# Reordering the head of an eight-core encoder layer: weights, second norm and a third pair of banks

**Profile.** How to read it: one execution, slowest core, us unless ns; L and a number is a source line. 1 busy time by engine, 2 the same in 40 slices (tenths; PEclk the granted TensorE clock), 3 DMA queues, 4 the chain that set the end, 5 groups by cost and what they waited for, 6 DMA issues and landing times.

```text
span 2875.6 us, 49720 instructions; the slowest of 8 cores (2870.0 to 2875.6 us)
## 1 busy us (share of the span) xinstructions
PE 2817.0 (98%) x14332; PEld 1266.8 (44%) x14332; DVE 1569.7 (55%) x2589; ACT 1311.6 (46%) x2092; POOL 504.0 (18%) x479
## 2 busy tenths in 40 slices
PE   6999999999999999999999999999999999999998
PEld 2444454444444444444445444444444444444443
DVE  3446646654566656665563545566555355546455
ACT  3122366643766562343346664343335667433223
POOL 0012200332031331220020032221011123220001
PEclk9999999999999999999999999999999999999999
DMA  8973733365286667344442112634443221225442
GB/s 200 226 168 106 176 101 117 113 145 132 60 211 136 168 165 194 122 142 133 154 130 76 60 66 63 202 111 132 140 147 96 73 66 57 70 88 171 137 142 101
DMA packets 101485, 366.58 MB, mean 127 GB/s; under 512 B 11760, under 2 KB 11760, under 8 KB 100976
## 3 DMA queue, kind: packets, MB, share of 16 engines
q1 hardware_dynamic: 79360, 284.22, 30.2%
q0 software_dynamic: 21872, 79.18, 14.5%
HBM read 325.61 MB, written 91.75 MB: 145 GB/s over the span
## 4 chain that ended last, share of the span: by engine, by line
PE 88%; ACT 5%; issue 3%; DVE 1%; DMA 1%; POOL 0%; ACTq 0%; DVEq 0%; SPq 0%; POOLq 0%
PE ps L830 23%; PE ps L860 19%; PE ps L1033 7%; PE ps L1056 4%; PE ps L1072 3%; PE ps L1041 3%; PE ps L919 2%; PE ps L924 2%; PE ps L893 2%; PE ps L900 2%; PE ps L912 2%; PE ps L975 2%; PE ps L907 2%; PE ps L886 2%; PE ps L961 2%
## 5 line engine op out<-in xcount | busy, mean ns | idle before, releaser
L830 PE MATMUL ps<-sb_xn,sb_ring 128*128 128x512 bf16 x3008 | 682.7, 382 | 12.9 <-DMA sb_ring<-w 7.9
L860 PE MATMUL ps<-sb_act,sb_ring 128*128 128x512 bf16 x2532 | 566.6, 379 | 2.1 <-DVE sb_h L1521 2.1
L830 PEld LDWEIGHTS ps<-sb_xn,sb_ring 128*128 128x128 bf16 x3008 | 283.3, 98 | 369.6 <-issue 50.9
L1521 DVE SCALAR_TENSOR_TENSOR sb_h<-ps,sb_h 128x512 f32<-128x512 f32 x384 | 261.9, 689 | 271.9 <-PE ps L860 270.9
L860 PEld LDWEIGHTS ps<-sb_act,sb_ring 128*128 128x128 bf16 x2532 | 241.0, 98 | 299.0 <-issue 17.2
L675 POOL TENSOR_TENSOR sb_rstd<-sb_rstd,sb_P 128x512 f32<-128x512 f32 x144 | 188.9, 1322 | 670.3 <-ACT sb_P L1127 667.9
L1305 ACT ACTIVATE sb_P<-ps 128x1024 bf16<-128x1024 f32 (+1 forms) x208 | 207.4, 997 | 216.8 <-PE ps L975 209.9
L1033 PE MATMUL ps<-sb_xn,sb_ring 128*128 128x512 bf16 x1024 | 231.4, 379 | 0.0
L1364 DVE SCALAR_TENSOR_TENSOR sb_xn<-sb_h,sb_gains,sb_rstd 128x512 bf16<-128x512 f32 x256 | 183.3, 744 | 27.1 <-ACT sb_rstd L1140 27.1
L949 PE MATMUL ps<-sb_xn,sb_ring 128*128 128x512 bf16 x832 | 195.9, 379 | 0.0
L1602 DVE SCALAR_TENSOR_TENSOR sb_tt<-sb_th,ps 128x512 f32<-128x512 f32 x128 | 87.6, 687 | 156.2 <-PE ps L1041 131.0
(11 more groups left out here) (116 smaller groups left out, 3837.1 us busy)
## 6 DMA issues: line engine op xcount, KB each, us to landing
sb_ring<-wb SPq DMA_DIRECT2D x379, 512.0 KB, 3.8
wb<-sb_ring SPq DMA_DIRECT2D x143, 512.0 KB, 5.9
sb_ring<-w POOLq DMA_DIRECT2D x99, 512.0 KB, 9.0
out<-sb_h POOLq DMA_DIRECT2D x24, 512.0 KB, 3.4
sb_h<-x SPq DMA_DIRECT2D x16, 512.0 KB, 11.8
sb_h<-x POOLq DMA_DIRECT2D x16, 512.0 KB, 7.6
out<-sb_h POOLq DMA_DIRECT2D x16, 256.0 KB, 2.3
sb_ring<-p POOLq DMA_DIRECT2D x4, 512.0 KB, 5.7
```

The lines of the kernel that those rows point to most:

```text
L830: mm = pe.matmul(b, lhsT=r[:, e, k, :], rhs=xn[n % 2][:, k, slab(s)], start=(k == 0), stop=(k == 7))
L860: mm = pe.matmul(b, lhsT=r[:, m % 2, c, :], rhs=act_b[:, 2 * c + s, :], start=(c == 0), stop=(c == nch - 1), skip_group_check=(d < ahead))
L1521: dve.scalar_tensor_tensor(out=h[n % 2][:, m, slab(s)], in0=ps[banks[d % 4]], scalar=0.25 if plain else 0.5, in1=h[n % 2][:, m, slab(s)], ...
```

**Starting point.**

| | before |
|---|---|
| time, median of 3 | 2875.94 us |
| profiled execution: time, span | 2876.6 us, 2875.6 us |
| TensorE busy | 2817.0 us (98%) |
| VectorE busy | 1569.7 us (55%) |
| ScalarE busy | 1311.6 us (46%) |
| GpSimd busy | 504.0 us (18%) |
| gate and up matmuls, line 830, idle before | 12.9 us, 7.9 of it until weights landed |
| down matmuls, line 860, idle before | 2.1 us |

**Reference program.**

```python
def rms_norm(x, gain):
    y = xf * lax.rsqrt(jnp.mean(xf * xf, axis=-1, keepdims=True) + EPS)
    return y * gain

def swiglu_ffn(x, w_gu, w_down):
    g, u = jnp.split(x @ w_gu, 2, axis=-1)      # 1024 -> 2 x 2816
    return (jax.nn.silu(g) * u) @ w_down        # 2816 -> 1024

h = h + 0.5 * swiglu_ffn(rms_norm(h, ffn1_norm), ffn1_w_gu, ffn1_w_down)
# then: two attention branches on rms_norm(h), gated and merged, W_out,
h = h + 0.5 * swiglu_ffn(rms_norm(h, ffn2_norm), ffn2_w_gu, ffn2_w_down)
h = h + sigmoid(rms_norm(h) @ W_pg) * (p @ W_pe)
```

**Modification.**

- SyncE issues the second slab of x after the last pair of the first slab has landed. GpSimd issues the first weight unit as before, the second when the second slab's first pair has landed, the next four when its third pair has (as before).
- The second slab's eight squares go to the attention's P buffers, which are not yet in use, so that none waits for a sum. They, the Ln and the Exp stand ahead of ScalarE's first tanh; VectorE makes the eight xn products of the second slab ahead of its first gate product; TensorE makes the eight sums between the gate and the up matmuls of the first group.
- Group 2 of the program uses banks 4 and 5; later groups use pair (i - 1) % 2 instead of i % 2, in every plain third of the program.
- The bias tables and the second pass's x are issued at other units of the weight stream.

```diff
+SECOND_X = (12, 13, 15, 16, 18, 19, 21, 22)
...
+    def bare_square(j):
+
+        return sq[j % NSQ][:, :] if j < 8 else P[(j - 8) // 2][:, j % 2, :]
+
+    def gate_bank(i):
+
+        return 2 * i if i < 3 else 2 * ((i - 1) % 2)
+
...
+        sp.wait_ge(s_x[0][6], 16)
         for k in range(0, 8, 2):
             sp.dma_start(out=h[0][:, k:k + 2, slab(1)], in_=x_d[0, :, k:k + 2, slab(1)]
                          ).then_inc(s_xs[k], 16)
...
-            if 8 <= U < 24 and U % 2 == 0:
-                k = (U - 8) // 2
-                if k == 0:
-                    sp.wait_ge(s_xn, 16)
-                    sp.dma_start(out=biasA, in_=biasA_d).then_inc(s_bias, 16)
-                    sp.dma_start(out=biasB, in_=biasB_d).then_inc(s_bias, 16)
+            if U == 10:
+                sp.dma_start(out=biasA, in_=biasA_d).then_inc(s_bias, 16)
+                sp.dma_start(out=biasB, in_=biasB_d).then_inc(s_bias, 16)
+            if U in SECOND_X:
+                k = SECOND_X.index(U)
                 sp.dma_start(out=h[1][:, k, :], in_=x_d[1, :, k, :]).then_inc(s_x[1][k], 16)
...
         pool.wait_ge(s_x[0][4], 16)
+        casts_until(0)
+        pool.wait_ge(s_xs[0], 16)
         casts_until(1)
         pool.wait_ge(s_xs[4], 16)
         casts_until(NSLOT - 1)
...
-            pe.matmul(ps[6 + s], lhsT=ones_bf[:, :], rhs=sq[j % NSQ][:, :],
+            pe.matmul(ps[6 + s], lhsT=ones_bf[:, :], rhs=bare_square(j),
...
-                    b = take(2 * (g % 2) + e, s_act if e else s_wg,
+                    b = take(gate_bank(i) + e, s_act if e else s_wg,
                              q * 44 + c0 * 2 + g + 1 if e else i + 1)
...
-                    if job == (0, 0):
-                        for j in share(2 * g + e - 1, 3, 8):
-                            bare_sum(0, 0, 8 + j)
+                    if job == (0, 0) and g == 0 and e == 0:
+                        for j in range(8, 16):
+                            bare_sum(0, 0, j)
...
-                if j >= NSQ:
+                if NSQ <= j < 8:
                     act.wait_ge(s_nsum, nsum_at(n, gi, j - NSQ))
-                out = sq[j % NSQ][:, :]
+                out = bare_square(j)
...
-                if job == (0, 0) and g < 2:
-                    for j in range(8 + 3 * g, 11 + 5 * g):
+                if job == (0, 0) and g == 0:
+                    for j in range(8, 16):
                         square(0, 0, j)
+                    norm_ln(0, 0, 1)
+                    norm_exp(0, 0, 1)
...
-            dve.scalar_tensor_tensor(out=wg[s][:, :], in0=th[s][:, :], scalar=1.0, in1=ps[2 * s],
+            dve.scalar_tensor_tensor(out=wg[s][:, :], in0=th[s][:, :], scalar=1.0, in1=ps[gate_bank(i)],
...
-                    if job == (0, 0) and g == 1:
+                    if job == (0, 0) and g == 0:
                         for j in range(8, 16):
                             xn_out(0, 0, j)
```

More of the change, by code:

```diff
@@ L1167, in half_tanh @@
         def half_tanh(i):
-            act.activation(out=take_th(i % 2, s_wg, i + 1), in_=ps[2 * (i % 2)], func=AF.Tanh,
+            act.activation(out=take_th(i % 2, s_wg, i + 1), in_=ps[gate_bank(i)], func=AF.Tanh,
                            scale=0.5).then_inc(s_th, 1)
@@ L1173, in sigmoid_by_exp @@
             t = take_th(i % 2, s_wg, i + 1)
-            act.activation(out=t, in_=ps[2 * (i % 2)], func=AF.Exp, scale=-1.0).then_inc(s_sg, 1)
+            act.activation(out=t, in_=ps[gate_bank(i)], func=AF.Exp, scale=-1.0).then_inc(s_sg, 1)
             act.wait_ge(s_sg, 2 * g + 1)
@@ L1236, in ffn @@
                     half_tanh(i)
-                if job == (0, 0) and g == 1:
-                    norm_ln(0, 0, 1)
-                    norm_exp(0, 0, 1)
                 if job and job not in BARE:
@@ L1473, in gate_by_tanh @@
             dve.wait_ge(s_wg, i + 1)
-            dve.tensor_tensor(out=act_b[:, slot, :], in0=ps[2 * s + 1], in1=wg[s][:, :],
+            dve.tensor_tensor(out=act_b[:, slot, :], in0=ps[gate_bank(i) + 1], in1=wg[s][:, :],
                               op=ALU.mult).then_inc(s_act, 1)
@@ L1481, in gate_by_sigmoid @@
                 dve.wait_ge(s_act, a - 1)
-            dve.tensor_tensor(out=wg[s][:, :], in0=th[s][:, :], in1=ps[2 * s],
+            dve.tensor_tensor(out=wg[s][:, :], in0=th[s][:, :], in1=ps[gate_bank(i)],
                               op=ALU.mult).then_inc(s_wg, 1)
```

**Forecast.** TensorE was taken to bound the kernel (98% of the span). 2875.9 - 7 for the head + 13 for bank waits, less about 2 us for later slack, gave 2880 us, within 2870 to 2887.

**Effect.** Slower: a run takes 0.54% more time than it did.

The changed kernel takes 2891.36 us (median of 4 runs, 2890.01 to 2893.37) beside 2876.12 us before (4 runs, 2874.99 to 2876.5): ratio 1.0054, 95% interval 1.0038 to 1.007. It is 15.2 us slower; 2880 us was forecast, within 2870 to 2887, with slower by over 0.2% at 0.34.

What follows compares the result with a forecast made beforehand.

Steps and rivals of the forecast that it cites:

- the bank waits: From the fourth group on, first down matmuls of plain thirds wait for the last gate product's read: some 13 us lost.
- four tanh thirds: Thirds with a tanh, under the same new bank rule: said to add little to the down matmuls' waits.
- Nine thirds: Attention-side thirds with three-pass sigmoid: waits before the downs alternating between about 2.4 and about 0.4 us, some 13 us.
- later slack: After the added waits, later in the program: slack takes back less than about 2 us of the loss.
- the head: Program start, second slab normed ahead of the first gates: products end some 8 us earlier, giving about 7 us.
- the end of the second slab's xn products: At the head: sums by 27, then Ln, Exp and the eight products (5.39 us) to about 34.
- sixteen matmuls in 6.35 us: At the head: TensorE, waiting for x between gate and up, starts the second group's matmuls at the low clock.

**Why the prediction found the wait and came out too low.**

**The main cause.** The kernel became slower because, from the fourth gate group on, the two pairs of banks changed places: the last group of every plain third now fills banks 0 and 1, and the first down output asks for bank 0, which VectorE has not yet read. On the slowest core TensorE waited 16.5 us in nine such places, and on every core it then ran at half clock behind at least one of them. With the old parity put back under the new head the kernel took 2871.3 us instead of 2891.4; with the new parity kept and the down outputs started at bank 2 it took 2871.9; with the bank rule alone in the kernel before, the mean span of the eight cores rose by 20.0 us.

**Right: where the time is lost.** The forecast named this wait and read it from the trace before: gate products that ended 2.6, 0.3 and 2.3 us after the downs had begun. The waits became 2.80, 0.47 and 2.45 us on the slowest core.

**Mis-sized: the bank waits, put at 13 us.** The nine waits sum to 13.9 to 16.5 us on the eight cores. With the small overlaps that the first down matmul had before (0.1 us each) and about 0.3 us at each of the four tanh thirds, which were said to add little, the down outputs lose 15.5 to 18.6 us in all. Nine thirds were filled in from three readings as an alternation of about 2.4 and 0.4; on one core the middle three measured 0.69, 1.58 and 2.77 and the last two 0.99 and 1.65, and on the slowest core one of the middle three was 3.31.

**The step that failed: about 2 us taken back by later slack.** The forecast let later slack absorb 2 us of the waits, and put nothing for the clock. Nothing was taken back. TensorE is busy 98% of the time, and the added waits arrive whole at the end: on one core -7.3 for the head, +16.0 of waits and +5.1 of half clock make +13.8, and its last third's down matmuls start 13.2 us later. In place of the 2 us of slack stands a cost. After a wait of 2.80 us one core's next fourteen matmuls took 4.87 us at a granted clock that fell to 0.50 (1.2 GHz), another's 3.18 at 1.00, so 1.7 us each time. There are 18 such stretches in the middle of the span over the eight cores, one to three on each, 3.8 us in the mean. Fourteen of them, 3.0 us, stand behind a bank wait. The other four stand behind a 2.33 us wait on ScalarE that the kernel before has too, without a loss of clock; the new head with the old parity shows four like them, so they are not the bank rule's alone.

The page "TensorE: Matmul & The Clock Gate" of the Trainium skill (Terms) puts the cost at the throttled time times one minus the clock's ratio, which at 0.50 is half of it. The trace agrees: half of the 3.30 us from 474.70 to 478.00, which one core ran at 0.50, is 1.65 us, an estimate by that page, and the matmuls there took 1.69 us longer. The same page of the Trainium skill ("A second HAM failure mode: psum-queue depth-cycling") tells of a kernel that cycled through PSUM banks and lost clock by frequent small idles between its groups. The trace agrees in part: here too waits for a bank came ahead of the lower clock, but single ones of 2.4 to 2.8 us and not frequent small ones.

**Nearly right: the head, put at 7 us.** From start to first down matmul it gives 3.9 to 7.4 us on the eight cores, 6.0 in the mean, and the end of the second slab's xn products, estimated at about 34, was 34.3. (The sixteen matmuls in 6.35 us that the forecast priced at the low clock were so only in part: the first thirteen start 0.43 us apart, the last three faster.) With the old parity the head gives 7.0 us in the mean up to there, but in the time of the whole kernel only about 5: 2871.3 beside 2875.5 to 2877.7. On four of its cores the spans are 2862.1 to 2863.9, 7 to 12 us below the same cores' before, and these show no half clock at the head. The three cores that show it there also have a half-clock stretch near 1210 us that no core of the kernel before has, and two of them are the slowest (2870.8 and 2871.2). The two do not always go together: with the third pair left out, four cores have the stretch near 1210 us and none at the head. Why the clock falls there now and not before stays open.

**The sum.** Forecast: -7 + 13 - 2 = +4. Measured, in the mean of the eight cores: -6.0 for the head, +16.3 for the waits behind it, +3.8 for the half clock, +14.1 in all, where the mean span grew by 14.0. Of the 10 us that were missed, about 3 are in the waits, 6 where the forecast had slack, and 1 in the head. The runs with one part each say the same: -6.4 for the head with the old parity and +20.0 for the bank rule alone make +13.6. The bank rule was priced at 11 and cost 20: about 16 in waits and the rest in clock.

**What to carry to other kernels.**

A new order of buffers has to be followed to the seams with every other user of them: here one extra pair for one group shifted a parity that a tuned hand-over relied on 13 times later in the program, and a gain of 5 us became a loss of 15. On an engine that is busy all the time, price each new wait at its full length, and by these traces one of 2 to 3 us at up to 1.7 us more for the clock. When a reordering is local, keep the steady state's assignment as it was, or turn the next user's order with it: either took one line.

**What the runs showed of the hardware that was not expected.**

- TensorE's granted clock fell to 0.50 behind a wait of 2.80 us on one core and stayed at 1.00 behind the same wait on another, in the same execution. In the changed kernel five of eight cores lost it near 474 us, and all eight near 1034 us, where the wait was 2.77 us.
- A wait of 2.33 us that the kernel before passes at 1.00 on all eight cores was followed by 0.50 on four of them near 1222 us in the changed kernel, and on three near 1210 us with the new head and the old parity. A change early in the program can so cost clock at a wait that it does not touch.
- The half clock at the head is not certain. In the kernel before, the stretch from 22 to 45 us has a mean granted clock of 0.85 on all eight cores. In the run with the new head and the old parity, the stretch from 22 to 45 us has a mean granted clock of 1.00 on core 1 and 0.85 on core 4 (windows of both cores; PEclk is the third number from the end), and their spans are 2862.1 and 2871.2 us.

```profile
22.00:45.00 23.00, 20.91 (x94) 9.05 (x95) 12.70 (x19) 8.22 (x13) 3.17 (x6) 1.00 1.04 236
...
22.00:45.00 23.00, 20.25 (x75) 7.72 (x74) 10.72 (x16) 9.49 (x15) 3.06 (x6) 0.85 1.04 223
```
